# Attention block on eight cores: compression inputs staged by four blocks, queries begun inside the projection pass, attention's tables loaded beside the compression

## The chip, the cores and the metric

The kernel is one program that runs on all 8 cores of one Trainium2 chip. Each core reads the whole sequence, builds the keys and values of all 16384 tokens for itself, and computes queries, attention and the feed-forward part for its own 2048 tokens (16 chunks of 128). The cores exchange nothing. The metric is the device time of the slowest core in microseconds (us).

## The reference, cut to what matters

```python
u = rms_norm(h, norm_mix_pre[l])
(q_n, kc_n, vc_n, ks_n, vs_n, kw_n, vw_n, g_n,
 q_s, k_s, v_s, gate_a, gate_b) = jnp.split(u @ w_in[l], IN_OFFSETS, axis=-1)
kc = compress_kv(kvr(kc_n), cmp_pos_k[l], cmp_w1_k[l], cmp_w2_k[l])
vc = compress_kv(kvr(vc_n), cmp_pos_v[l], cmp_w1_v[l], cmp_w2_v[l])
o_a = nsa_attention(q_n, kc, vc, ks_n, vs_n, kw_n, vw_n, g_n, bias_nsa)   # compressed, selected, window
o_b = swa_sink_attention(q_s, k_s, v_s, attn_sinks[l], bias_swa)
y = sigmoid(gate_a) * (o_a @ w_up_nsa[l]) + sigmoid(gate_b) * (o_b @ w_up_swa[l])
h = h + rms_norm(y @ w_out[l], norm_mix_post[l])
h = h + rms_norm(jnp.square(relu(rms_norm(h, ...) @ w_mlp_in[l])) @ w_mlp_out[l], norm_mlp_post[l])

def compress_kv(kv, pos, w1, w2):          # blocks of 32 tokens, one every 16, 2 groups of 64 columns
    kb = kv.reshape(b, s // 16, 16, g, d)
    blocks = concatenate([kb[:, o:o + n_cmp] for o in range(2)], axis=2) + pos
    return gelu(blocks.transpose(0, 1, 3, 2, 4).reshape(b, n_cmp, g, 32 * d) @ w1) @ w2
```

## The kernel before, in words

The program runs in stages, and between two of them `end_stage` (L262 holds its waits) lets all five engines meet. This case is about the first three.

**Stage A** (`stage_a`) goes over the sequence in 32 blocks (`tb`) of 512 tokens. SP loads a block of x transposed (`load`, L356, two DMAs of 1 MB, two buffers `xq`). ACT squares it (L417), PE sums the squares (`stat`, L509), ACT makes the root (L424, L428), DVE the normalised block `uT` (L460), and PE multiplies it with the K and V weights (L529, L539, L544, L558). ACT copies the columns that the compression needs out of PSUM (`p_kcn`, `p_vcn`, L444) into `stg`, two instructions of 256 columns each, and SP stores each block to the DRAM tensors `kcnT` and `vcnT` (`store`, L362): two DMAs a block, each of 128 x 4 runs of 128 numbers (256 bytes). Every second block holds a chunk of the core's own: SP then also stores `uT`'s last 128 tokens to `uo_d` (L389) and six small tensors (L373 to L376). POOL casts weights and tables on the side. At `tb == 30` SP loads the first half of the own normalised tokens back as `uq[0]` (L398), into the place of `xq[0]`.

**Stage C** (`stage_c`) makes the queries and the compressed keys and values. 32 query tiles of 8 matmuls of 512 columns (L726) go through four PSUM tiles; ACT (even ones, L661) and DVE (odd ones, L691) scale them into four buffers `qst`, and SP stores each (L627) to `qn_d` or `qs_d`. The second half of the query weights `WQ[1]` (POOL, L598) and of the tokens `uq[1]` (SP, L617) is loaded at the stage's start. Then four passes of the compression follow (keys and values, two groups each): per pass `hidden` has 4 tiles of 16 matmuls (L742), ACT applies the gelu (L679), and the small `second` layer (L755, L761) gives `KC` and `VC`. The input of a pass is loaded by POOL in two DMAs (L638) into `XR` as it lies in DRAM, and then put into the matmul's order `X2` by one instruction of ACT (L660, L664, L669) and one of DVE (L690, L693, L697), each over 128 x 4096 numbers. `X2` has the places of `uq`, so a pass's reordering also waits until the queries, or the pass two before, have read them (`x2_ready`).

**Stage D** (`stage_d`) is the attention, a fixed list of passes (`AttnPlan`), paced by PE (L992, L994, L1009) and ACT's exponentials (L947). At its start POOL sends four small DMAs and clears eight tiles (L859 to L864), ACT's queue loads the first window keys and the three bias tables `BW`, `BS`, `BA` (L854, L938), SP's queue loads the first queries (L874), window values (L878) and the rest. PE's first scores wait for all eight clears, the first window scores for `BW` and `BS`.

The last stages (projections and feed-forward) are not touched.

## Time and profile before

| | |
|---|---|
| three runs, slowest core | 2879.85, 2881.01 (median), 3083.67 us |
| the profiled execution's own time | 2884.36 us |
| its span (core 1, the slowest) and the other cores' | 2882.8 us; 2865.3 to 2881.7 us |
| busy: PE, ACT, DVE, POOL | 2676.5 (93%), 1783.5 (62%), 981.9 (34%), 88.0 us (3%) |
| chain that ended last | PE 81%, DMA 6%, DVE 3%, SP's queue 3%, issue 3%, ACT 2% |
| DMA | 237.07 MB, 216783 packets, 109264 of them under 512 bytes |
| costliest group | L947 ACT, exponentials, x1216, 1170.3 us busy |
| TensorE clock of core 1, mean | 0.964 of 2.4 GHz |

Busy time is the sum of an engine's instructions; the "chain" is followed back from the last instruction to whatever released each step. A tile's name stands with what it was made from (`p_q<-xq,WQ`); `xq` also names `uq` and `X2`, which are views of it. "SPq" and "ACTq" are the two engines' DMA issues, and a landing is counted from an issue to its last byte. The clock is what the throttle granted, 1.00 being 2.4 GHz and 0.50 being 1.2 GHz.

### The profile page before, as it was taken

To read this page: it belongs to the slowest core of one execution; us is meant where nothing else is said; L and a number is where in the kernel's file an instruction comes from. 1 tells how busy PE (TensorE), PEld (TensorE's weight loads), DVE (VectorE), ACT (ScalarE), POOL (GpSimd) and SP (SyncE) were. 2 spreads that over 40 slices of the span, in tenths; PEclk is the share of its full clock that TensorE was granted. 3 is DMA by queue.
4 is the path that set the end of the run, shared out by engine and by line. 5 is a ranking of instruction groups with operands and counts; after the bars stand their busy time and mean duration, and the time that the engine had idled before them with its cause. 6 is when DMAs were issued, how large, how long until landed. Compare 5 with 4: busy or idle time off the path is not lost.

```text
span 2882.8 us, 49270 instructions; the slowest of 8 cores (2865.3 to 2882.8 us)
## 1 busy us (share of the span) xinstructions
PE 2676.5 (93%) x16288; PEld 1448.5 (50%) x16288; DVE 981.9 (34%) x2306; ACT 1783.5 (62%) x1960; POOL 88.0 (3%) x185
## 2 busy tenths in 40 slices
PE   7999986568899999999999999999979998999998
PEld 3555542222343333333333333333337877888887
DVE  4776651334543333331230312121003454223222
ACT  4544430753587889888989888899962433233222
POOL 1000000000100000000000000000000000000000
PEclk9999998786899999999999999999999999999999
DMA  8999967415433322221110000000134444001100
GB/s 229 247 251 245 246 178 159 90 41 80 79 59 65 52 43 32 47 40 35 27 25 8 14 21 3 11 1 8 66 101 166 125 147 146 30 31 39 51 16 30
DMA packets 216783, 237.07 MB, mean 82 GB/s; under 512 B 109264, under 2 KB 194384, under 8 KB 206912
## 3 DMA queue, kind: packets, MB, share of 16 engines
q1 hardware_dynamic: 188512, 167.03, 20.6%
q0 software_dynamic: 27520, 63.85, 12.0%
q8 instruction: 145, 2.38, 0.3%
q10 hardware_dynamic: 512, 3.05, 0.3%
q14 instruction: 94, 0.77, 0.1%
HBM read 223.22 MB, written 73.20 MB: 103 GB/s over the span
## 4 chain that ended last, share of the span: by engine, by line
PE 81%; DMA 6%; DVE 3%; SPq 3%; issue 3%; ACT 2%; DVEq 0%; ACTq 0%
PE psS L992 22%; PE psO L1009 19%; PE pG L1372 5%; PE psS L994 5%; PE pZ L1395 4%; PE pU L1395 4%; PE pG L1286 3%; PE pU L1372 3%; DMA xq<-xb 2%; PE pZ L1311 2%; PE p_v L558 2%; PE p_h L742 2%; DMA qn_d<-qst 2%; PE psM L1035 1%; PE pU L1298 1%
## 5 line engine op out<-in xcount | busy, mean ns | idle before, releaser
L947 ACT ACTIVATE PT<-psS 128x1024 bf16<-128x1024 f32 x1216 | 1170.3, 1012 | 208.6 <-PE psS L994 184.9
L992 PE MATMUL psS<-QA,KT 127*128 127x512 bf16 (+1 forms) x2176 | 668.4, 379 | 2.9 <-ACT PT L947 1.9
L1009 PE MATMUL psO<-PT,VAf 128*128 128x512 bf16 x2176 | 648.5, 379 | 5.0 <-DVE OT L1120 3.5
L1120 DVE CAST OT<-psO 65x512 bf16<-65x512 f32 x128 | 87.9, 687 | 854.4 <-PE psO L1009 836.3
L1009 PEld LDWEIGHTS psO<-PT,VAf 128*128 128x128 bf16 x2176 | 209.9, 98 | 269.7 <-issue 20.7
L992 PEld LDWEIGHTS psS<-QA,KT 127*128 127x128 bf16 (+1 forms) x2176 | 152.9, 96 | 353.4 <-issue 320.6
L460 DVE SCALAR_TENSOR_TENSOR uT<-xq,gn,rs 128x512 bf16<-128x512 f32 x256 | 172.4, 745 | 123.0 <-ACT rs L428 123.0
L417 ACT ACTIVATE sq<-xq 128x2048 bf16<-128x2048 f32 x64 | 122.0, 1915 | 95.7 <-DMA xq<-xb 95.6
L1561 DVE TENSOR_TENSOR GH<-yT 128x512 bf16<-128x512 bf16 x128 | 54.3, 424 | 317.4 <-ACT yT L1477 317.3
L1372 PE MATMUL pG<-u,W1m 128*128 128x256 bf16 x1376 | 158.5, 273 | 0.0
L994 PE MATMUL psS<-BS,ident 128*128 128x512 bf16 x384 | 152.4, 397 | 0.0
L1372 PEld LDWEIGHTS pG<-u,W1m 128*128 128x128 bf16 x1376 | 134.6, 98 | 15.6
L1395 PE MATMUL pZ<-GH,KT 128*128 128x256 bf16 x1024 | 114.4, 273 | 0.0
L1395 PE MATMUL pU<-GH,KT 128*128 128x256 bf16 x1024 | 114.4, 273 | 0.0
L558 PE MATMUL p_v<-WV,uT 128*128 128x128 bf16 (+3 forms) x1024 | 111.5, 267 | 0.0
L1395 PEld LDWEIGHTS pU<-GH,KT 128*128 128x128 bf16 x1024 | 100.2, 98 | 11.6
L1395 PEld LDWEIGHTS pZ<-GH,KT 128*128 128x128 bf16 x1024 | 100.2, 98 | 11.6
L1405 ACT ACTIVATE GH<-pG 128x512 bf16<-128x512 f32 x64 | 38.2, 597 | 107.1 <-PE pG L1286 106.8
L1477 ACT ACTIVATE yT<-pG 128x512 bf16<-128x512 f32 x86 | 51.4, 597 | 84.5 <-PE pG L1372 81.2
L509 PE MATMUL p_st<-sq,ones 128*128 128x512 bf16 x256 | 65.6, 394 | 31.7 <-ACT sq L417 31.7
L947 ACT ACTIVATE PC<-psS 128x1024 bf16<-128x1024 f32 (+1 forms) x80 | 73.5, 938 | 33.9 <-PE psM L1035 24.8
L558 PEld LDWEIGHTS p_v<-WV,uT 128*128 128x128 bf16 x1024 | 83.4, 98 | 19.7
(207 smaller groups left out, 2999.5 us busy)
## 6 DMA issues: line engine op xcount, KB each, us to landing
xq<-xb SPq DMA_DIRECT2D x64, 1024.0 KB, 9.1
w_d<-w_m POOLq DMA_DIRECT2D x64, 256.0 KB, 4.2
xoE<-xT_own SPq DMA_DIRECT2D x8, 1024.0 KB, 5.7
W1m<-w_d POOLq DMA_DIRECT2D x2, 4096.0 KB, 24.5
ht_d<-xoE SPq DMA_DIRECT2D x8, 1024.0 KB, 5.4
KT<-w_d POOLq DMA_DIRECT2D x2, 4096.0 KB, 13.9
QA<-qn_d SPq DMA_DIRECT2D x88, 64.0 KB, 2.5
xoE<-ht_d SPq DMA_DIRECT2D x5, 1024.0 KB, 5.9
```

Source lines behind the costliest of these rows:

```text
L417: ACT.activation(sq[:, 4 * h:4 * h + 4, :], xt[s][:, 4 * h:4 * h + 4, :], AF.Square).then_inc(squared, 1)
L460: DVE.scalar_tensor_tensor(uT[s][:, kc, :], xt[s][:, kc, :], gn[:, 0, kc:kc + 1], rs[s][:], ALU.mult, ALU.mult).then_inc(u_done, 1)
L509: mm = PE.matmul(p_st[:], ones[:], sq[:, kc, :], start=(kc == 0), stop=(kc == 7))
L558: mm = PE.matmul(pv, u[:, kc, 128 * t4:128 * t4 + 128], WV[:, kc, 0:w], start=(kc == 0), stop=(kc == 7))
L947: ACT.activation(probs(ps, pi), psS[q % 2][:, 0:ps.width(pi), :].rearrange("p a c -> p (a c)"), AF.Exp).then_inc(exp_done, 1)
L992: mm = PE.matmul(psS[q % 2][:, h2, :], lhsT, rhs, start=True, stop=not biased)
L994: mm = PE.matmul(psS[q % 2][:, h2, :], ident[:], bias, start=False, stop=True)
L1009: mm = PE.matmul(psO[ps.idx % 2][:], v, pr[:, h2 * 512:(h2 + 1) * 512], start=(i == 0), stop=(i == ps.n - 1))
L1120: DVE.tensor_copy(OT[ps.idx % NOT][0:65, :], psO[ps.idx % 2][0:65, :]).then_inc(evacuated, 1)
L1286: mm = PE.matmul(pG[n % 2][:, a, :], Wg[:, kc, a, fc * 128:(fc + 1) * 128], uE[eb % 2][:, kc, :], start=(kc == 0), stop=(kc == 7))
L1372: mm = PE.matmul(pH[n % 3][:, b, :], W1m[:, kc, hc * 128:(hc + 1) * 128], u2[:, kc, :], start=(kc == 0), stop=(kc == 7))
L1395: mm = PE.matmul(pF[m % 2][:, b, :], W2m[m // 2][:, hc, c0:c0 + 128], hid[:, hc, :], start=(hc == 0), stop=(hc == 31))
```

## The change

**Staging.** `kcnT` and `vcnT` become [128, 16, 1024]: token 16n+r lies at [r, n]. ACT copies a block's 512 columns with one instruction that reads PSUM with a step of 16 numbers and writes 16 runs of 32. Four blocks share a staging buffer; each tensor is stored once per four blocks (keys after blocks 3, 7, ..., values after 1, 5, 9, ..., 29, 31), in one DMA of 128 x 16 runs of up to 128 numbers. That makes 17 stores in place of 64, with about as many runs of 256 bytes. Three staging buffers stand in the places of `KC`, `band` and the first query tile `QA00`, so the clear of `KC` goes and `band` is loaded later.

**Compression inputs.** `x2_load` reads the DRAM tensor straight into the matmul's order (64 x 8 runs of 2 KB a DMA). `XR` and the eight reordering instructions go. Passes 0 and 3 use a tile of their own, `X2a`, passes 1 and 2 `uq[0]` and `uq[1]`, each loaded once its readers are done. The weights `w1` of both passes go to the places of `WQ`.

**Queries.** The order of the tiles is now all 16 with `WQ[0]`, then all 16 with `WQ[1]`. Four of the 32 are made at the end of stage A. `WQ[1]` has the place of `sq` and is loaded once the last sums of squares are done, `uq[1]` at `tb == 31`, once the last `uo_d` store has landed. The buffers `qst` are eight, in the place of `uT`.

**Tables.** After the last query store, in stage C, SP loads `BW`, `BS`, `BA` (in the places of `uT` and `WK`), `band` and `QA00`. In stage D the loads of these go, POOL clears before its DMAs, and PE and DVE wait for each cleared tile only where they use it. ACT's root now writes its logarithm into `rs`, without `lnA`.

```diff
@@ -201,8 +201,8 @@
...
-    kcnT = scratch("kcnT", [128, S])
-    vcnT = scratch("vcnT", [128, S])
+    kcnT = scratch("kcnT", [128, 16, 1024])
+    vcnT = scratch("vcnT", [128, 16, 1024])
...
@@ -278,34 +278,65 @@
...
+        uTw, WKw = sbP("uTw", [128, 8192], BF16), sbP("WKw", [128, 3072], BF16)
...
+        QT = [(4 * half + hp, ob) for half in range(2) for ob in range(4) for hp in range(4)]
+        NQA = 4
+        qst = [uTw[:, 512 * n:512 * n + 512] for n in range(8)]
...
+            sq = WQ[1]
+            uT = [uTw[:, 4096 * i:4096 * i + 4096].rearrange("p (k n) -> p k n", k=8) for i in range(2)]
...
+            stg = [t.rearrange("p (r n) -> p r n", r=16) for t in
+                   (KC[:].rearrange("p g n -> p (g n)"), band[:].rearrange("p i n -> p (i n)"), QA00[:].rearrange("p s n -> p (s n)")[:, 0:2048])]
...
+                if i == 0:
+                    return 2 * (tb // 4) + 1, 128 * (tb // 4), tb % 4
+                m = (tb + 2) // 4
+                return 2 * m, max(0, 128 * m - 64), tb - max(0, 4 * m - 2)
...
-                POOL.memset(KC[:], 0.0).then_inc(init_done, 1)
...
+                POOL.wait_ge(stat_done, 2 * NB)
+                POOL.dma_start(out=WQ[1][:], in_=w_Q.ap()[:, 512:1024].rearrange("(kc p) n -> p kc n", p=128)).then_inc(wq_in[1], 16)
...
@@ -356,12 +388,13 @@
...
-                    s = tb % 2
-                    SP.wait_ge(stg_done, 4 * tb + 4)
                     for i in range(2):
-                        SP.dma_start(out=dst[i][:, :, tb * 32:(tb + 1) * 32, :],
-                                     in_=stg[s][:, i, :].rearrange("p (w n l) -> p w n l", w=4, l=4)).then_inc(stg_out[s], 16)
-                    if s == 1:
+                        if last_of(i, tb):
+                            use, n0, place = group(i, tb)
+                            nn = 32 * place + 32
+                            SP.wait_ge(stg_done, 2 * tb + i + 1)
+                            SP.dma_start(out=(kcnT, vcnT)[i].ap()[:, :, n0:n0 + nn], in_=stg[use % 3][:, :, 0:nn]).then_inc(stg_out[use % 3], 16)
...
+                    if tb == 31:
+                        SP.wait_ge(uo_out, 16 * 16)
+                        SP.dma_start(out=uq[1], in_=uo_d.ap()[:, :, 1024:2048]).then_inc(uq_in[1], 16)
...
@@ -438,13 +472,16 @@
...
-                        if tb >= 2:
-                            ACT.wait_ge(stg_out[s], 32 * (tb // 2))
-                        for b in range(2):
-                            ACT.activation(stg[s][:, i, 256 * b:256 * b + 256].rearrange("p (u n l) -> p u n l", u=2, l=4),
-                                           pp[:].rearrange("p (n u l b) -> p b u n l", u=2, l=4, b=2)[:, b], AF.Copy).then_inc(stg_done, 1)
+                        use, _, place = group(i, tb)
+                        if place == 0 and use >= 3:
+                            ACT.wait_ge(stg_out[use % 3], 16 * (use // 3))
+                        ACT.activation(stg[use % 3][:, :, 32 * place:32 * place + 32], pp[:].rearrange("p (n r) -> p r n", r=16),
+                                       AF.Copy).then_inc(stg_done, 1)
...
@@ -557,6 +597,14 @@
...
+                PE.wait_ge(ln_done, NB)
+                PE.wait_ge(stg_done, 2 * NB)
+                PE.wait_ge(ks_copied, 2 * NB)
+                PE.wait_ge(k2_copied, NB // 2)
+                PE.wait_ge(wq_in[0], 16)
+                PE.wait_ge(uq_in[0], 16)
+                for n in range(NQA):
+                    query(n, p_qa[n])
...
@@ -570,11 +618,9 @@
...
-            WQ.append(sbC("WQ1", [128, 8, 512], BF16))
-            qst = [sbC(f"qst{i}", [128, 512], BF16) for i in range(4)]
-            XR = [sbC(f"XR{i}", [128, 2, 1024, 4], BF16) for i in range(2)]
-            X2 = uq
-            W1 = [sbC("W1_0", [128, 16, 256], BF16)[:], WQ[0][:].rearrange("p k (a n) -> p (k a) n", a=2)]
+            X2 = [sbC("X2a", [128, 8, 1024], BF16)[:], uq[0], uq[1]]
+            X2.append(X2[0])
+            W1 = [w[:].rearrange("p k (a n) -> p (k a) n", a=2) for w in WQ]
...
-                POOL.dma_start(out=WQ[1][:], in_=w_Q.ap()[:, 512:1024].rearrange("(kc p) n -> p kc n", p=128)).then_inc(wq_in[1], 16)
-                for m in range(2):
-                    for i in range(2):
-                        POOL.memset(G[m][i][:], 0.0).then_inc(g_zero, 1)
-                x2_load(POOL, 0)
+                POOL.memset(KC[0:64, :, 1023:1024], 0.0).then_inc(c_zero, 1)
+                for i in range(2):
+                    POOL.memset(G[1][i][:, 511:512], 0.0).then_inc(c_zero, 1)
+                x2_load(0)
+                POOL.wait_ge(q_mm, 16)
                 w_load(0)
-                x2_load(POOL, 1)
                 POOL.wait_ge(q_mm, 24)
+                x2_load(1)
+                POOL.wait_ge(q_mm, 32)
                 w_load(1)
-                for i in range(2, 4):
-                    x2_load(POOL, i)
+                x2_load(2)
+                POOL.wait_ge(h_done, 4)
+                x2_load(3)
...
+                SP.wait_ge(tab_cast, 96)
+                SP.dma_start(out=BW, in_=ntw_d.ap()).then_inc(tab_in, 16)
+                SP.dma_start(out=BS, in_=nts_d.ap()).then_inc(tab_in, 16)
+                SP.dma_start(out=BA, in_=nta_d.ap()).then_inc(ba_in, 16)
+                SP.dma_start(out=band[:], in_=band_in.ap()).then_inc(band_sem, 16)
+                SP.dma_start(out=QA00[0:64, 0, :].rearrange("p (r q) -> p r q", r=4),
+                             in_=qn_d.ap().rearrange("(r d) t -> d r t", d=64)[:, 0:4, 0:128]).then_inc(qa00_in, 16)
...
-                src = (kcnT, vcnT)[kv].ap()[64 * g:64 * g + 64, :].rearrange("p (b u n l) -> p b u n l", b=2, u=2, l=4)
...
+                src = (kcnT, vcnT)[kv].ap()[64 * g:64 * g + 64].rearrange("p (ul b) n -> p b ul n", b=2)
                 for b in range(2):
-                    eng.dma_start(out=XR[i % 2][64 * b:64 * b + 64], in_=src[:, b]).then_inc(x2_in[i % 2], 16)
...
+                    POOL.dma_start(out=X2[i][64 * b:64 * b + 64], in_=src[:, b]).then_inc(x2_in[i], 16)
...
-                for n in range(0, 32, 2):
...
-                    if n >= 4:
-                        ACT.wait_ge(qst_out[n % 4], 16 * (n // 4))
-                    if n == 24:
-                        x2_ready(ACT, 0)
-                        ACT.activation(*x2_order(0, 0), AF.Copy).then_inc(x2_done[0], 1)
-                    ACT.activation(qst[n % 4][:], p_q[n % 4][:], AF.Copy, scale=SCALE).then_inc(q_copied[0], 1)
+                    if n >= 8:
+                        ACT.wait_ge(qst_out[n % 8], 16 * (n // 8))
+                    ACT.activation(qst[n % 8], p_q[n % 4][:], AF.Copy, scale=SCALE).then_inc(q_copied[0], 1)
...
-                    if i in (1, 2):
-                        x2_ready(ACT, i + 1)
-                        ACT.activation(*x2_order(i + 1, 0), AF.Copy).then_inc(x2_done[0], 1)
...
-                    if n == 0:
-                        PE.wait_ge(uq0_in, 16)
-                    if hp == 0 and ob >= 2:
-                        PE.wait_ge(uo_in[ob - 2], 16)
-                    if n in (0, 8):
-                        PE.wait_ge(wq_in[hp // 4], 16)
-                    if n >= 4:
+                    if n == 8:
+                        PE.wait_ge(uq_in[1], 16)
+                    if n == 16:
+                        PE.wait_ge(wq_in[1], 16)
+                    if n >= 8:
                         PE.wait_ge(q_copied[n % 2], n // 2 - 1)
...
+                    POOL.memset(VWj[p][:, 650:714], 0.0).then_inc(d_zero, 1)
+                    POOL.memset(V2j[p][:, 260:324], 0.0).then_inc(d_zero, 1)
+                for g in range(2):
+                    POOL.memset(score[g][:], 0.0).then_inc(d_zero, 1)
+                for g in range(2):
+                    POOL.memset(Mtok[g][:], 0.0).then_inc(d_zero, 1)
+                for p in range(2):
                     for g in range(2):
                         POOL.dma_start(out=QA[p][g][126:127, :, :], in_=b31_in.ap()[:, g]).then_inc(b31_in_qa, 16)
-                for g in range(2):
-                    POOL.memset(VWj[g][:, 650:714], 0.0).then_inc(d_zero, 1)
-                    POOL.memset(V2j[g][:, 260:324], 0.0).then_inc(d_zero, 1)
-                    POOL.memset(score[g][:], 0.0).then_inc(d_zero, 1)
-                    POOL.memset(Mtok[g][:], 0.0).then_inc(d_zero, 1)
...
-                qa_load(0, 0)
                 vw_load(0)
...
             def act():
                 kw_load(ACT, 0)
-                ACT.wait_ge(tab_cast, 96)
-                for table, src_d, table_in in ((BW, ntw_d, tab_in), (BS, nts_d, tab_in), (BA, nta_d, ba_in)):
-                    ACT.dma_start(out=table[:], in_=src_d.ap()).then_inc(table_in, 16)
...
 
-                PE.wait_ge(const_in, 64)
-                PE.wait_ge(d_zero, 8)
+                PE.wait_ge(const_in, 48)
+                PE.wait_ge(band_sem, 16)```

**Where instructions move.** SP's rows at the end of stage A, the last block and what follows, before (`xq_14` and `xq_15` are the tokens `uq[0]` and `uq[1]`):

```order
L398 DMA xq_14<-uo_d 128x8x1024
L389 DMA uo_d<-uT_22 1024x1x128
L362 DMA kcnT<-stg_26 512x1x128
L362 DMA vcnT<-stg_26 512x1x128
L362 DMA kcnT<-stg_27 512x1x128
L362 DMA vcnT<-stg_27 512x1x128
L373 DMA kw_d<-kst_29 64x640
...
L376 DMA v_d<-v2st_35 128x260
L617 DMA xq_15<-uo_d 128x8x512 x2
L627 DMA qn_d<-qst_44 128x512
```

And the same place of the changed kernel (`xq_18` and `xq_19` are `uq[0]` and `uq[1]`; `uTw` holds `qst`, `KC` and `band` are staging buffers here):

```order
L431 DMA xq_18<-uo_d 128x8x1024
L422 DMA uo_d<-uTw 1024x1x128
L434 DMA xq_19<-uo_d 128x8x1024
L396 DMA kcnT<-KC 2048x1x128
L396 DMA vcnT<-band 2048x1x64
L406 DMA kw_d<-kst_26 64x640
...
L409 DMA v_d<-v2st_32 128x260
L677 DMA qn_d<-uTw 128x512 x16
L677 DMA qs_d<-uTw 128x512 x16
L667 DMA WKw<-ntw_d 128x1024
L668 DMA uTw<-nts_d 128x8192
```

The load of `uq[1]` moves from behind the small stores, where stage C begins, to ahead of the last two staging stores; the tables follow the query stores.

ACT's rows in stage C before, from the last query tiles to the end of the second pass:

```order
L660 ACTIVATE xq_14<-XR_48 128x1024x4
L661 ACTIVATE qst_44<-p_q_64 128x512
L661 ACTIVATE qst_46<-p_h_62 128x512
L661 ACTIVATE qst_44<-p_q_64 128x512
L661 ACTIVATE qst_46<-p_h_62 128x512
L662 ACT_TABLE_LOAD
L664 ACTIVATE xq_15<-XR_49 128x1024x4
L679 ACTIVATE G_57<-p_h_61,cb_55 128x512
L679 ACTIVATE G_58<-p_h_62,cb_55 128x512
L679 ACTIVATE G_59<-p_h_63,cb_55 128x511
L679 ACTIVATE G_60<-p_h_61,cb_55 128x511
L669 ACTIVATE xq_14<-XR_48 128x1024x4
```

And of the changed kernel:

```order
L693 ACTIVATE uTw<-p_q_54 128x512
L693 ACTIVATE uTw<-p_h_52 128x512
L694 ACT_TABLE_LOAD
L706 ACTIVATE G_47<-p_h_51,cb_45 128x512
L706 ACTIVATE G_48<-p_h_52,cb_45 128x512
L706 ACTIVATE G_49<-p_h_53,cb_45 128x511
L706 ACTIVATE G_50<-p_h_51,cb_45 128x511
L706 ACTIVATE G_47<-p_h_52,cb_45 128x512
```

The long copies from `XR` are gone from between the query copies and from between the gelu instructions. On PE nothing changes its order except that four query tiles stand before the stage's end.

## Rows read from the trace of the kernel before

**Rows 1.** Stretches of the span: length, busy time by engine (count), PEclk, DMA share, GB/s.
```profile
core 1: us, PE busy (x) PEld busy (x) DVE busy (x) ACT busy (x) POOL busy (x), PEclk, DMA share, GB/s
30.00:180.00 150.00, 149.25 (x973) 85.29 (x972) 107.88 (x198) 79.22 (x104) 3.04 (x14) 1.00 0.89 249
180.00:370.00 190.00, 176.59 (x1106) 97.76 (x1105) 128.36 (x238) 91.24 (x120) 7.21 (x23) 0.99 0.96 246
421.40:429.50 8.10, 0.00 (x0) 0.00 (x0) 1.83 (x6) 0.24 (x1) 0.00 (x0) 0.83 0.20 57
429.50:638.70 209.20, 133.93 (x616) 56.56 (x616) 58.74 (x34) 99.52 (x39) 11.98 (x19) 0.80 0.43 86
638.70:650.00 11.30, 1.12 (x2) 0.21 (x3) 0.00 (x0) 1.88 (x2) 4.13 (x12) 0.63 0.89 300
650.00:720.00 70.00, 58.10 (x199) 18.38 (x200) 31.00 (x114) 23.32 (x27) 6.73 (x13) 0.62 0.55 76
```
**Rows 2.** The chain that ended last, 421 to 650: start, length, what.
```profile
433.89 28.36 DMA qn_d<-qst
...
489.32 3.45 PE p_q L726 x16
...
526.09 13.10 DMA qs_d<-qst
...
604.18 10.86 DVE xq L697
...
629.61 6.92 PE p_h L742 x32
639.92 9.83 DMA BS<-nts_d
```
**Rows 3.** Waits in stage C, 429.5 to 638.7: us in total, times, longest.
```profile
PE p_q L726 <- ACT qst L661: 40.3, 3, 17.6
...
PE p_h L742 <- ACT G L679: 31.4, 3, 13.4
```
**Rows 4.** Time order, PE's first query matmuls in stage C.
```profile
429.54 5.56 PE L726 MATMUL p_q<-xq,WQ 128*128 128x512 bf16 x16 [8.17 <-SPq L262]
```
**Rows 5.** Waits in the span's first 480 us: us in total, times, longest.
```profile
PE p_st L509 <- ACT sq L417: 31.7, 13, 11.1
```
**Rows 6.** SP's DMA issues at the end of stage A, in time order.
```profile
410.40 0.55 SPq L389 DMA_DIRECT2D uo_d<-uT  x1
...
426.45 0.43 SPq L376 DMA_DIRECT2D v_d<-v2st  x1
```
**Rows 7.** DMA queues, 404 to 412: KB each, us to landing.
```profile
xq<-uo_d SPq DMA_DIRECT2D x1, 2048.0 KB, 11.4
uo_d<-uT SPq DMA_DIRECT2D x1, 256.0 KB, 7.0
```
**Rows 8.** SP's queue, 393 to 396: packets, MB, share of 16 engines.
```profile
q1 hardware_dynamic: 2942, 0.74, 109.9%
```
**Rows 9.** L362, the staging stores' issues on SP: ns min/median/max.
```profile
L362 SPq DMA_DIRECT2D kcnT<-stg x32: 524/1392/9522, 40.1 to 413.5; - x32
```
**Rows 10.** L444, ACT's staging copies: ns min/median/max.
```profile
L444 ACT ACTIVATE stg<-p_kcn x64: 365/375/384, 33.3 to 411.3; 128x256 bf16<-128x256 f32 x64
```
**Rows 11.** DMA issues in stage C, 429.5 to 638.7: KB each, median us to landing.
```profile
qs_d<-qst SPq DMA_DIRECT2D x16, 128.0 KB, 2.1
WQ<-w_Q POOLq DMA_DIRECT2D x1, 1024.0 KB, 21.3
```
**Rows 12.** DMA issues at stage D's start, 638.7 to 650: KB each, us to landing.
```profile
VWj<-vw_d SPq DMA_DIRECT2D x2, 162.5 KB, 6.1
...
KWj<-kw_d ACTq DMA_DIRECT2D x1, 160.0 KB, 3.8
```
**Rows 13.** PE's first instructions in stage D, in time order.
```profile
643.60 0.58 PE L992 MATMUL psS<-QA,KC 64*128 64x512 bf16 x1 [5.53 <-POOL Mtok L864]
...
650.02 0.58 PE L992 MATMUL psS<-QA,KWj 64*128 64x512 bf16 x1 [5.30 <-DMA BS<-nts_d]
```

More of the change, by code:

```diff
@@ L315, in stage_a @@
             kw_copied, k2_copied, hv_done = sem("a_kw_copied"), sem("a_k2_copied"), sem("a_hv")
[L316 removed]
+            stg_out = [sem(f"stg{i}_out") for i in range(3)]
             uo_out = sem("uo_out")
@@ L500, in dve @@
                         DVE.tensor_copy(GS[:, j, :], p_v1[:, 1, 384:408]).then_inc(v1_copied, 1)
+                for n in range(1, NQA, 2):
+                    DVE.wait_ge(q_mm, n + 1)
+                    DVE.tensor_scalar(qst[n], p_qa[n][:], SCALE, None, ALU.mult).then_inc(q_copied[1], 1)
             def pe():
@@ L615, in sp @@
             def sp():
-                for ob in range(2, 4):
-                    SP.dma_start(out=uq[1][:, :, 512 * ob - 1024:512 * ob - 512], in_=uo_d.ap()[:, :, 512 * ob:512 * ob + 512]).then_inc(uo_in[ob - 2], 16)
                 for n in range(32):
                     SP.wait_ge(q_copied[n % 2], n // 2 + 1)
-                    q_store(SP, n)
-                for i in range(4):
-                    SP.wait_ge(qst_out[i], 16 * 8)
-            def q_store(eng, n):
+                    q_store(n)
@@ new lines, in sp @@
+                for i in range(8):
+                    SP.wait_ge(qst_out[i], 64)
+                SP.wait_ge(tab_cast, 96)
[5 more added lines that the diff above has]
+                             in_=qn_d.ap().rearrange("(r d) t -> d r t", d=64)[:, 0:4, 0:128]).then_inc(qa00_in, 16)
@@ L775, in pe @@
                         mm.then_inc(c_done, 1)
-                    for done in x2_done:
-                        PE.wait_ge(done, i + 1)
+                    PE.wait_ge(x2_in[i], 32)
                     for nb in range(2):
@@ L1002, in values @@
                         PE.wait_ge(evacuated, ps.idx - 1)
+                    if pi == 0 and ps.kind == "win" and ps.j == ps.g == 0:
+                        PE.wait_ge(d_zero, 4)
                     PE.wait_ge(exp_done, q + 1)
```

127 lines of the change are left out of this document (59 added, 68 removed).

## The prediction, made before the changed kernel ran

> **What bounds the kernel now.** I first read the stretches of the span by engine [rows 1], to see which of the changed stages leaves PE idle. PE does 2676.5 of the 2882.8 us, and in stage A between 30 and 180 it is busy 149.3 of 150 us: nothing is to be had there. From 180 to 370 it is busy 176.6 of 190, beside DMA engines at 0.96. At stage A's end it stands still for 8.1 us. In stage C, 209.2 us long, PE is busy 133.9 us and its clock is 0.80 on the mean, and at stage D's start it does 1.1 us in 11.3. So 75 + 10 us of idleness, and what the low clock costs besides, lie in stage C and just behind it.
>
> The chain in order of time then says what ends these waits [rows 2]: a store of a query tile that takes 28.4 us, another of 13.1 us, DVE's reordering of a compression input (10.9 us), the table `BS` (9.8 us). The waits say it from PE's side [rows 3]: 40.3 us in three waits for `qst` (the copy out of PSUM waits for its buffer, the buffer for its store), 31.4 us in three waits for the gelu, which stands on ACT behind the reordering. Where nothing is late, PE does two query tiles in 3.45 us (at 489.32), 1.73 us for one, and two hidden tiles of 16 matmuls in 6.92 us (at 629.61), 3.46 us for one [rows 2].
>
> **Stage C, rebuilt.** The reordering, eight instructions, goes; its work is done by stage A's copies. 28 query tiles by 1.73 are 48.4 us. 16 hidden tiles by 3.46 are 55.4 us. Stage C ends at 638.7, 2.2 us behind the last hidden tile (629.61 + 6.92 = 636.5): the last gelu, second layer and copy. For the other second-layer groups and the two position products, nine small things, I allow 5 us; each could be nothing or, at most, that tail of 2.2 us. Sum 48.4 + 55.4 + 2.2 + 5 = 111.0 us. PE starts it behind a gap, as now; then its first 16 matmuls took 5.56 us [rows 4] in place of 3.45, so 2 us more: 113.0 us.
>
> What must be on time for this. The copies now have eight buffers: the store of one must land within seven tiles or so, 12 us. Undisturbed ones land in 2.1 us [rows 11], the late ones had 8 MB of other loads issued beside them. Now 2 MB (pass 0's input) run beside the first stores. For what stays of this wait I take 4 us, between 0 and the 13.1 of the mildest late store. `w1` of pass 0 is issued after 16 tiles, 12 of them in stage C, with 27 us to go until it is needed; the same kind of load landed in 21.3 us in the crowded stage [rows 11]. Each further input has at least two passes' tiles or the queries ahead of it. ACT's queue has no long instruction left ahead of a gelu. Stage C then takes 117 us in place of 209.2: **92 us less**.
>
> **Stage A's end.** Four tiles (6.9 us) on PE fill the 8.1 us of the gap [rows 1], in which PE waited for SP's small stores: the last is issued at 426.45 [rows 6]. They cost nothing themselves. But SP's queue has more in it now. `uq[1]` may be issued only when the `uo_d` store has landed: issued at 410.40, landing 7.0 us later [rows 6, 7], and later still, as `WQ[1]` is loaded beside it; I take 419. Its 2 MB land 11.4 us later if they do as `uq[0]` did [rows 7], at 430. Behind it on the queue stand the two staging stores, 2048 runs each, and the six small stores, for which the stage's end waits. 2942 runs of 256 bytes took 1.10 of 3 us on 16 engines [rows 8]: 18 ns each on one engine, so 2.3 us for a store of 2048. 430 + 4.6 + 2.5 for the small ones: about 437 against 429.5, **7.5 us more**. Bounds: 0, if `uq[1]` slips in beside them, and 15, if `WQ[1]` holds it up for its 6.6 us again.
>
> **Stage A's loop.** The staging stores' bytes and runs are the same, in 17 DMAs instead of 64. All 16 bursts stand now behind the load of an even block and ahead of that of an odd one, where before each block had its two small ones. So 1024 runs (1.2 us of 16 engines) move from one side to the other. PE waits only 31.7 us in all for a square that waits for x [rows 5]. `band`'s 0.5 MB leave the crowded stretch, about 2 us at its 246 GB/s [rows 1]. I take **3 us less**, bounds 10 less and 10 more. ACT's one copy of 512 columns with a step of 64 bytes replaces two of 256 with a step of 8 bytes, 0.375 us each [rows 10]: 0.6 us if the step is free, 1.5 if each number took twice as long. Between 180 and 370 ACT is busy under half the time [rows 1], so neither reaches PE.
>
> The Trainium skill (DMA: Bandwidth & Descriptors, Specifications) asks for transfers of at least 512 bytes for line rate; the change gathers four blocks and still stores runs of 256. Its rule speaks against the larger burst. By that rule taken hard, each run costing twice the 18 ns of the row, 17 bursts would hold the engines 39 us longer (an estimate), about 20 of them in the crowded stretch. By the row itself they hold them no longer than today. The trace does not agree with the rule so far: 0.74 MB in 3 us is 247 GB/s [rows 8], the rate of the whole stretch [rows 1].
>
> **Stage D's start.** Now PE gets its first scores 4.9 us after the stage's start, because of the clears, and the window scores at 650.02, 11.3 us after it, because of `BS` [rows 13]. Tables, `band` and the first queries are 3.3 MB, issued after the last query store, with some 60 us of hidden tiles over them; without that cover they cost the 11.3 us again. What is late next are the window keys and values: 3.8 us after ACT's issue, 6.1 us for SP's in today's crowd [rows 12]. I take 4.3 us in place of 11.3: **7 us less** (bounds 4 and 8). In the 70 us behind this PE's clock was 0.62 on the mean, and PE busy for 58.1 us [rows 1]. With a gap of 4 us instead of 12, some of that goes. If all went, PE would save 0.38 x 58, 22 us, but it waits there for DVE's short steps too. I take **3 us less**, bounds 0 and 15.
>
> **Sum.** -92 + 7.5 - 3 - 7 - 3 = -97.5. From the profiled execution's 2884.4 this gives 2786.9. The median of the runs shown is 2881.0, 3.4 lower, so 2783.
>
> **The rivals.**
> 1. The saving is larger. Stage D's head keeps the full clock (12 more), the crowded stretch of stage A loses its 13 us of waits, stage A's end does not grow (7 less). Two of the three: about 2763. For it: PE will have been fed without a break for over 100 us when stage D starts. Against it: its clock was at 1.2 GHz again for the first matmuls after gaps of 8.2 us [rows 4] and 5.5 us [rows 13].
> 2. The stores are late still. The queries now come at full pace with an input and `w1` loads beside them on the same DMA engines, and a store that takes 28.4 us [rows 2] returns, or pass 3's input, issued after pass 0's tiles behind the tables, is late by 10 to 15. Price 15 to 35 us: 2798 to 2818. For it: a DMA of 128 KB did take 13.1 us beside a single 2 MB load (at 526.09) [rows 2]. Against: that load had runs of 16 KB, these have 2 KB.
> 3. The other side: the bursts block SP. SP puts a store's runs on the rings itself, and one of 512 runs already held it for 9.5 us at worst (median 1.4) [rows 9]. If a burst holds it four times as long, the next x load is issued late. 17 bursts by the median's fourfold, 5.6 us, give 95 us: 2878, no change. At 5.7 us a burst the whole saving is gone, and from 9.1 us the kernel is slower by over 2%; at 9.5 us it takes 2945. Against it: such issues were long because the ring was full, not because of their own runs (524 ns at least, for 512).
> 4. The change does not do what it says, since the transfers that were late (query stores) were late for another reason. But the reordering's 31 us of waits go in any case: it falls into rival 2.
>
> **How the numbers follow.** The forecast, 2770 to 2798, 0.60; rival 1 (2750 to 2770) 0.14; rival 2 (2798 to 2823) 0.19; rival 3 0.07, of which 0.05 within 2% and 0.02 slower by more. For this kernel 2%, 58 us, is about what a measurement can tell from no change; the limit is 2823. So faster 0.93, same 0.05, slower 0.02. The range of 8 in 10 leaves out the lower half of rival 1 and the upper part of 2: 2760 to 2814.
>
> **What the changed profile would show.** Stage C 111 to 118 us from its first query tile to stage D, and no wait for `qst` over 5 us; waits above 10 us mean rival 2. The gelu instructions follow their hidden tiles by under 1 us. Stage A's last small store issued near 434, and PE's gap behind its four tiles about 8 us. PE busy 30 to 180 as now; the issue of a 2048-run store above 6 us on the median means rival 3. The window scores 4 to 5 us into stage D. I am wrong if stage C is above 130 us or stage A's loop ends 10 us later.

## The result, and the profile after it

The changed kernel takes 2802.3 us (median of four executions, 2801.8 to 2806.6) against 2881.6: ratio 0.9716, 95% interval 0.9693 to 0.9739 (the two medians divided give 0.9725). **79 us less, 2.8% faster.** The prediction was 2783 (2760 to 2814). All times below are of executions in which both halves of the chip ran at the same clock, unless it is said otherwise.

The stretches of the changed kernel's slowest core, core 0, columns as in [rows 1]: stage A's first part, its crowded part, its end, stage C, stage D's head and what follows it.

```profile
core 0: us, PE busy (x) PEld busy (x) DVE busy (x) ACT busy (x) POOL busy (x), PEclk, DMA share, GB/s
30.00:180.00 150.00, 149.38 (x959) 85.50 (x970) 107.55 (x198) 77.10 (x78) 2.84 (x10) 1.00 0.86 246
180.00:370.00 190.00, 170.71 (x1062) 95.65 (x1075) 123.06 (x228) 85.83 (x85) 7.66 (x21) 0.97 0.91 234
428.30:444.40 16.10, 7.21 (x34) 3.18 (x34) 3.22 (x8) 1.31 (x3) 0.07 (x3) 0.86 0.81 208
444.40:563.80 119.40, 113.67 (x575) 51.12 (x584) 14.45 (x28) 22.24 (x33) 10.55 (x17) 0.95 0.70 154
563.80:570.00 6.20, 2.54 (x6) 0.70 (x7) 0.26 (x1) 1.90 (x3) 4.08 (x12) 0.70 0.56 133
569.00:640.00 71.00, 59.08 (x206) 19.12 (x210) 32.74 (x122) 24.65 (x28) 6.76 (x13) 0.63 0.46 71
```

Stage C is 119.4 us long in place of 209.2 [rows 1], and PE is busy in it for 113.7. But the crowded stretch of stage A went the other way: PE 170.7 us of 190 against 176.6, at a lower DMA share (0.91 against 0.96). Stage A's end is 16.1 us, 7.2 of them query tiles.

The chain that ended last, same core, shows the three places where something is late: stage A's end, the input of compression pass 2, and stage D's head.

```profile
417.64 10.15 DMA uo_d<-uTw
427.86 0.56 SPq L434
428.51 0.62 SPq L396
429.23 8.76 SPq L396
438.30 1.45 SPq L406
...
442.34 1.70 DMA v_d<-v2st
444.22 0.14 issue
444.36 5.70 PE p_q L303 x13
```

```profile
499.43 30.92 DMA xq<-vcnT
530.35 0.62 issue
530.98 9.13 PE p_h L756 x31
...
555.07 6.92 PE p_h L756 x32
...
564.19 3.36 DMA VWj<-vw_d
567.54 0.14 issue
567.68 0.58 PE psS L1002
```

SP stands until 427.86 for the landing of the store into the source of `uq[1]` (L434); the last staging store (L396) then holds its queue for 8.8 us (it has 2048 runs, of 128 bytes), and the small stores come behind it. In stage C, pass 2's input takes 30.9 us, PE waits 4.0 us for it, and its next 31 matmuls take 9.1 us where 32 take 6.9: the clock had fallen. PE's wait, as the profile lists it (us in total, times, longest):

```profile
PE p_h L756 <- DMA xq<-vcnT: 4.0, 1, 4.0
```

There is no wait for `qst` left, and `BS` (9.83 us in [rows 2]) is gone from the chain; the window values (3.4 us) stand in its place.

The slowest cores of the two profiles, stage by stage: A's pass over the blocks to its last value matmul, 421.0 to 428.3 us (+7.3); from there to C's first query 8.5 to 16.0 (+7.5); to C's last hidden tile 206.6 to 117.3 (-89.3); the rest 2246.7 to 2238.8 (-7.9). Sum -82.4, 2882.8 to 2800.4.

The prediction was made on one core. The spans of all eight:

```profile
core 0: 2800.4 us, clock 0.975
core 1: 2789.6 us, clock 0.975
core 2: 2783.5 us, clock 0.976
core 3: 2800.0 us, clock 0.973
core 4: 2799.7 us, clock 0.975
core 5: 2787.4 us, clock 0.976
core 6: 2797.1 us, clock 0.974
core 7: 2773.2 us, clock 0.981
```

Of each neighbouring pair one core is 11 to 24 us behind the other. That alone is not new: in the profiled execution of the kernel before it is 4 to 16 us, and in others of its executions 1 to 25. New is how early it arises. At the end of A's pass the cores of a pair are 11 to 15 us apart, against 3 to 5 before: they reach it at 413.0 to 430.9 us, against 415.9 to 421.5. The mean is 421.7 against 418.7; the time of the kernel is that of the slowest.

### The profile page after: what moved, and what is told of

Same layout as the page of the kernel before. It is cut to its first block, busy times and chain, and to the rows that moved or that the text cites. A ratio compares the mean times of both kernels' runs of the same rounds, so it can differ in the third digit from the quotient of the medians.

```text
span 2800.4 us, 48866 instructions; the slowest of 8 cores (2773.2 to 2800.4 us)
## 1 busy us (share of the span) xinstructions
PE 2653.3 (95%) x16114; PEld 1447.5 (52%) x16288; DVE 939.3 (34%) x2302; ACT 1702.5 (61%) x1892; POOL 87.4 (3%) x183
## 3 DMA queue, kind: packets, MB, share of 16 engines
q1 hardware_dynamic: 189200, 169.91, 21.3%
q0 software_dynamic: 29056, 63.85, 12.1%
## 4 chain that ended last, share of the span: by engine, by line
PE 84%; DMA 5%; SPq 3%; DVE 3%; issue 2%; ACT 2%; DVEq 0%; POOL 0%; ACTq 0%; POOLq 0%
PE psS L1002 22%; PE psO L1021 19%; PE pG L1387 5%; PE psS L1004 5%; PE pZ L1410 4%; PE pU L1410 4%; PE pG L1301 4%; PE pU L1387 3%; PE p_v L598 3%; PE pZ L1326 2%; DMA xq<-xb 2%; PE pU L1313 2%; PE p_st L549 2%; PE psM L1047 1%; SPq L406 1%
## 5 line engine op out<-in xcount | busy, mean ns | idle before, releaser
L1002 PE MATMUL psS<-QA,KT 127*128 127x512 bf16 (+1 forms) x2176 | 668.4, 379 | 3.3 <-ACT PT L957 1.8
L1021 PE MATMUL psO<-PT,VAf 128*128 128x512 bf16 x2092 | 630.1, 379 | 11.5 <-DVE OT L1135 4.9
L1002 PEld LDWEIGHTS psS<-QA,KT 127*128 127x128 bf16 (+1 forms) x2176 | 153.1, 96 | 353.0 <-issue 319.6
L497 DVE SCALAR_TENSOR_TENSOR uTw<-xq,gn,rs 128x512 bf16<-128x512 f32 x256 | 172.4, 746 | 129.4 <-ACT rs L462 129.4
L453 ACT ACTIVATE WQ<-xq 128x2048 bf16<-128x2048 f32 x64 | 120.9, 1909 | 93.7 <-DMA xq<-xb 92.1
L1004 PE MATMUL psS<-uTw,ident 128*128 128x512 bf16 x365 | 145.3, 398 | 0.0
L598 PE MATMUL p_v<-WV,uTw 128*128 128x128 bf16 (+3 forms) x1024 | 111.5, 267 | 0.0
L549 PE MATMUL p_st<-WQ,ones 128*128 128x512 bf16 x256 | 66.5, 401 | 36.9 <-ACT WQ L453 36.9
L460 ACT ACTIVATE rs<-p_st,epst 128x512 f32<-128x512 f32 x32 | 22.0, 687 | 119.6 <-PE p_st L549 119.6
L598 PEld LDWEIGHTS p_v<-WV,uTw 128*128 128x128 bf16 x1024 | 83.4, 98 | 19.8
## 6 DMA issues: line engine op xcount, KB each, us to landing
xq<-xb SPq DMA_DIRECT2D x64, 1024.0 KB, 8.9
w_d<-w_m POOLq DMA_DIRECT2D x64, 256.0 KB, 4.5
xoE<-xT_own SPq DMA_DIRECT2D x8, 1024.0 KB, 5.7
ht_d<-xoE SPq DMA_DIRECT2D x8, 1024.0 KB, 5.9
xoE<-ht_d SPq DMA_DIRECT2D x5, 1024.0 KB, 5.8
```

The source lines that it names most:

```text
L453: ACT.activation(sq[:, 4 * h:4 * h + 4, :], xt[s][:, 4 * h:4 * h + 4, :], AF.Square).then_inc(squared, 1)
L497: DVE.scalar_tensor_tensor(uT[s][:, kc, :], xt[s][:, kc, :], gn[:, 0, kc:kc + 1], rs[s][:], ALU.mult, ALU.mult).then_inc(u_done, 1)
L549: mm = PE.matmul(p_st[:], ones[:], sq[:, kc, :], start=(kc == 0), stop=(kc == 7))
L598: mm = PE.matmul(pv, u[:, kc, 128 * t4:128 * t4 + 128], WV[:, kc, 0:w], start=(kc == 0), stop=(kc == 7))
L1002: mm = PE.matmul(psS[q % 2][:, h2, :], lhsT, rhs, start=True, stop=not biased)
L1004: mm = PE.matmul(psS[q % 2][:, h2, :], ident[:], bias, start=False, stop=True)
```

## The experiments

Theory B: the 2048-run bursts of the staging stores delay the x loads behind them; E: SP's order makes stage A's end late; T: the tables make pass 2's input late. They go with the changed kernel unless it says "before". The runs came in three groups, each on a chip of its own: experiments 1 to 4; 5 to 7 and the first of 8; the second of 8, then 9 and 10. Times are compared inside a group, ratios to the kernel before across groups. The changed kernel was not repeated in the middle group, so small differences there are read from the traces.

**1. The changed kernel again.**

> The changed kernel again, as the yardstick of this group: 2802 us, 0.972 of the kernel before. In its four timed runs so far one core of each neighbouring pair (0 and 1, 2 and 3, 4 and 5, 6 and 7) took 8 to 24 us longer than the other, and which of the two it was changed from run to run. Theory S (shared memory): this split comes back, with 13 us as its usual size. Rival: it was chance, and the cores lie within 6 us.

2803.3 us (2800.7 to 2805.6), ratio 0.9721 (0.9693 to 0.9749). The pairs split again, by 8 to 18 us in the profiled execution, and now cores 1, 2, 4 and 7 were the late ones; in the next it was 0, 3, 4 and 6. At the end of A's pass the pairs are 10 to 15 us apart. In each pair one core loses, and which one it is changes.

**2. Staging stores cut in two.**

```diff
-SP.dma_start(out=(kcnT, vcnT)[i].ap()[:, :, n0:n0 + nn], in_=stg[use % 3][:, :, 0:nn])
+half(i, use, n0, nn, 0)      # rows 0 to 7 now, rows 8 to 15 one block later
```

> Each four-block store of the compression staging (16 rows of 256 bytes per partition, 2048 runs) is cut into two of 8 rows, the second issued one block later, so that every block gets 1024 runs and none 2048. Theory B (bursts): the 7 us that the slowest core's pass over the blocks lost against the kernel before come from single bursts that make the next input load late; half the burst gives back 4 to 8 us, 2794 to 2798 us. Rival S (shared memory): the bytes and runs are the same, the loads late in the middle of the pass stay late: within 2 us of the changed kernel.

2796.3 us (2795.1 to 2796.5) against 2803.3: 7 us less. Theory B's numbers. The crowded stretch of its slowest core, then the x loads in that stretch (KB each, median us to landing) of the changed kernel's core 0 and of this one's core 3:

```profile
180.00:370.00 190.00, 180.93 (x1134) 101.16 (x1133) 131.37 (x243) 91.67 (x90) 7.23 (x23) 0.98 0.98 248
```

```profile
xq<-xb SPq DMA_DIRECT2D x28, 1024.0 KB, 12.1
```

```profile
xq<-xb SPq DMA_DIRECT2D x31, 1024.0 KB, 9.3
```

A load lands after 9.3 us, as in the kernel before, not 12.1, and the engines move 248 GB/s instead of 234. It is so on every core: medians of 9.2 to 9.6 us in the kernel before, 10.4 to 12.3 in the changed one and its repetition, 9.3 to 10.3 here. The bytes and runs are the same. That the bursts left the engines idle at other times, since a load may only be issued when its buffer is free, fits the lower rate, but is argued. The Trainium skill (DMA: Bandwidth & Descriptors, Queues, rings and completion order) says that an engine takes the descriptors of one queue in their order; the x loads and the stores are both on SP's, and the landing times agree. The pass ends at 409.0 to 416.6 us over the cores, mean 413.2, where the repeated changed kernel had 415.5 to 430.8, mean 421.9. That is also 5.5 us earlier than before the change (418.7), and the cores of a pair are 3 to 5 us apart there, as before the change, and not 10 to 15. The latest core gained 14.2 us there, but its span fell by 4.4 only (2794.7 against 2799.1): it gave back 1.2 at stage A's end, 5.3 in stage C, where pass 2's input came late (65.8 us of hidden tiles against 61.5), and 3.3 behind it.

**3. No staging stores.** The kernel leaves out the stores of the compression's inputs, so its keys and values are not the right ones; it reads `uo_d` in their place, in the same shape.

> Leaves out the stores of the compression staging; the compression reads its 4 x 2 MB from the stored normalized queries' input instead, in the same shape. Takes 8.4 MB in 32768 runs of 256 bytes out of the pass over the blocks. At the 238 GB/s of its middle that would be 35 us of transfer, but PE stood idle there for only 20 us between 30 and 390 us. Both theories B and S expect a gain here, which is their upper bound: the pass 10 to 18 us shorter, the end of the stage 7 us earlier as the last store's 8.8 us hold of SP is gone, together 2777 to 2790 us. Rival (the loads' own bytes and the indicator and table copies set the middle): the pass keeps its length and only the end's 7 us go: 2795 us.

2786.4 to 2790.7 us, 2787 in the middle: 16 us less. The pass ends at 402.8 to 412.5, mean 406.7: the stores cost it 15 us in all, and 9 of those were the size of the bursts. The pairs are 3 to 6 us apart at the end of the pass, and 8 to 15 us in span. So the bursts make the wide split inside the pass (this and experiment 2). The split of the spans is not theirs: the kernel before has it too. The landing time alone does not measure the gain: without any staging store an x load still lands after 8.4 to 11.1 us (median of each core), while PE waits for squares fell to 0 to 5.9 us between 180 and 370, from 8 to 19 in the changed kernel.

**4. `uq[1]` from POOL's queue.**

```diff
-SP.dma_start(out=uq[1], in_=uo_d.ap()[:, :, 1024:2048])   # tb == 31
+POOL.wait_ge(uo_out, 16 * 16)
+POOL.dma_start(out=uq[1], in_=uo_d.ap()[:, :, 1024:2048])
 POOL.dma_start(out=WQ[1][:], ...)
```

> The second half of the query input is loaded from POOL's queue instead of SP's, so that SP does not stand from 417.6 to 427.9 us behind the landing of the last store into its source, and the last stores of the staging go out before the small ones are ready. Theory E (SP's order makes the stage end late): the stage ends when its four queries are copied, near 437 instead of 444 us: 7 us less, 2795 us. Rival 1: the store of 1024 runs holds SP for 8.8 us wherever it stands and the small stores queue behind it: 0 to 3 us less, 2799 to 2802 us. Rival 2: POOL's load lands later, query 8 waits for it, and the gain is given back.

2803.8 to 2807.9 us: nothing gained, and by none of the three mechanisms expected. SP was free at 434 us. The chain of its core 3:

```profile
417.46 8.84 DMA uo_d<-uTw
...
426.88 0.92 POOL xq L380
427.79 18.31 POOLq L262
446.10 0.14 issue
```

L262 is the drain at a stage's end. POOL stood in it for 18.3 us; the load of `WQ[1]`, a casting load on its own queue issued at 427.79, landed 17.8 us later. So the drain seems to wait for what POOL's queue has under way. In the changed kernel the same load was issued at 410.80 and held nobody; this edit put it behind POOL's wait for `uo_d`. The experiment took one late end away and made another. It does say one thing of theory E: the last small store was issued at 433.67 instead of 442.34, but landed 9.1 us later instead of 1.7, beside the two loads. So with those loads there, freeing SP brought the last landing from 444.0 to 442.8 only. (The staging store that follows another one held SP for 5.0 us here; it has 2048 runs and not the 1024 of the expectation.)

**5. The same without that fault.** `uq[1]` goes to ScalarE's queue, and `WQ[1]` is loaded by POOL at stage C's start.

> The second half of the query input is loaded from ScalarE's queue, and the second half of the query weights is loaded from POOL's queue at the start of the second stage instead of the end of the first. The run with both on POOL's queue showed POOL's end of stage held until the weights had landed (18.3 us), while SP was free at 434 us. Theory E2 (two things end the stage: SP behind the store into its source, and POOL until its casting load has landed): with both gone the stage ends when the small stores have landed, 438 to 440 us for a pass that ends at 428 us, 4 to 6 us less: 2797 to 2799 us. Rival: the second half of the input now lands beside the last stores, which come later for it, and the stage's end stays 16 us behind the pass: 2803 us.

2790.3 to 2793.2 us, and 2825.4 once. From the pass's end to C's first query the slowest core takes 13.4 us, the others 9 to 13, instead of 16 to 18 (experiment 1). The chain of the stage ends in the last small store's landing:

```profile
431.44 7.05 DMA v_d<-v2st
```

Two things were moved, the input's load and that of the weights, and the run does not separate them. The run's ratio, 0.9737 (0.9682 to 0.9792), carries the one high execution; without it 2791.9 to the 2876.5 of the kernel before on that chip is 0.9706. The stage's end is shown by the trace; the gain in time is only shown with the others, in 9.

**6. Tables behind pass 2's input.**

```diff
 SP.wait_ge(tab_cast, 96)
+SP.wait_ge(x2_in[2], 32)
 SP.dma_start(out=BW, in_=ntw_d.ap())
```

> Attention's three tables, the band and the first query tile are loaded beside the compression as in the changed kernel, but only after the input of its third pass has landed (SP waits for it). In the changed kernel that input was issued at 498.7 us beside the tables, took 30.9 us, and PE stood 4.0 us for it. Theory T (the tables share the DMA engines with it): it lands by 515 us, the 4.0 us wait and the slow first matmuls behind it go, 4 to 6 us less than the changed kernel's 2803 us: 2797 to 2799 us; the tables still land before attention begins at 564 us. Rival (the input's own short pieces, w1v and the casting queue make it late): it lands after 520 us in any case, and nothing changes: 2802 to 2804 us.

2792.6 and 2821.1 us: too far apart to show 4 to 6 us. By the trace, theory T. SP's first table on core 4, the slowest:

```profile
515.45 0.32 SPq L668 DMA_DIRECT2D WKw<-ntw_d  x1
```

So the input had landed 18 us after its issue, not 31; no core waits for it, and all sixteen hidden tiles come at full clock (59.4 to 59.5 us for the sixteen on every core, against 61.5 to 67.2): from C's first query to its last hidden tile 110.7 us on the slowest core, against 117.3.

**7. All queries in stage C** (`NQA = 0`).

> All 32 query tiles in the second stage, none at the end of the projection pass, everything else as in the changed kernel. Theory E (the first stage's end is set by SP's stores, not by PE): the end of the first stage stays where it is, 16 us after the pass over the blocks, and the second stage grows by four tiles of 1.8 us: 7 us more than 2803 us, 2810 us. Rival (PE's four tiles lengthen the stage's end as much as they shorten the next): no change, 2803 us.

2803.1 to 2807.1 us, ratio 0.9755 (0.9738 to 0.9772) against 0.9716 to 0.9721. That is some 10 us more, but the intervals overlap a little, and the chips differ: the size is not settled. The trace says theory E. On its cores 4 to 7, which ran at the usual clock, the stage's end is 16 to 18 us as with the four tiles in it, so at A's end they are free; in C they take 6.6 us more (57.1 us from the first query to the last on the mean core, against 50.5).

**8. Two on the query stores' waits.** First the changed kernel with four `qst` buffers instead of eight.

> The query tiles of the second stage go through four staging buffers instead of eight. In the kernel before, with four, PE waited 40.3 us for them; in the changed kernel a query store lands after 4.3 us in the middle of all and 11.5 us at most, a tile comes every 1.8 us. Theory Q (the waits came from the input loads that shared the engines with the stores, and the buffers only cover what is left): four buffers cover 7 us, only the stores beside the input loads wait, 2 to 5 us more than 2803 us. Rival (the eight buffers removed the waits): 15 us more or above, 2818 us.

2793.3 to 2798.1 us, ratio 0.9720 (0.9703 to 0.9738), as for the changed kernel: no loss that the intervals can show. PE waits for the copies into `qst` for at most 1.1 us on any core, and on the slowest not at all; its waits in stage C are one of 1.3 us for pass 2's input and one of 0.9 us:

```profile
PE p_h L756 <- DMA xq<-vcnT: 1.3, 1, 1.3
...
PE p_vo L775 <- DVE VCf L731: 0.9, 1, 0.9
```

The wait for pass 2's input is shorter than the 3.7 us of core 7 in experiment 1, and theory T accounts for it: here the first table went out 9.5 us behind that input (504.57 against 495.1), there 1.9 us. After this gap of 1.3 us the clock stayed at 1.00. Then the other way round, the kernel before with its loads later:

```diff
+POOL.wait_ge(q_mm, 12)
 x2_load(POOL, 0)
+POOL.wait_ge(q_mm, 16)
 w_load(0)
+POOL.wait_ge(q_mm, 20)
 x2_load(POOL, 1)
```

> The kernel before, with one thing changed: POOL's loads for the compression (two inputs and the first layer's weights, 5.2 MB) are issued behind query 12, 16 and 20 instead of at the second stage's start. Four query buffers, inputs and all else as before. Theory Q (the 40.3 us that PE waited for query buffers came from loads that shared the DMA engines with the stores): the waits fall to 5 to 15 us, 25 to 35 us less than the kernel before, 0.988 to 0.991 of it. Rival 1 (it takes eight buffers): less than 10 us. Rival 2 (the loads now come late for the compression): the waits go, and PE waits as long for the first reordered input.

2868.0 to 2873.0 us, ratio 0.9955 (0.9941 to 0.9970): 13 us less than the kernel before, not 25 to 35. Waits of its slowest core in 426 to 560:

```profile
PE p_q L729 <- ACT qst L664: 23.1, 4, 17.2
PE p_h L745 <- ACT G L682: 13.1, 1, 13.1
...
PE p_q L729 <- DVE qst L694: 6.8, 1, 6.8
```

40.3 us [rows 3] became 29.9. PE's rows behind its three longest waits for `qst`, the wait in brackets, say where these lie:

```profile
446.98 3.61 PE L729 MATMUL p_q<-xq,WQ 128*128 128x512 bf16 x16 [3.38 <-ACT qst L664]
486.98 3.35 PE L729 MATMUL p_q<-xq,WQ 128*128 128x512 bf16 x8 [6.82 <-DVE qst L694]
511.00 5.01 PE L729 MATMUL p_q<-xq,WQ 128*128 128x512 bf16 x16 [17.23 <-ACT qst L664]
```

Only the first falls beside `WQ[1]` and the 2 MB of inputs, which the change moves into stage A. The other two, 24.1 us, come behind the delayed loads, issued between 454.6 and 477.3: the waits moved with the loads. So the loads make the stores late, and with the changed kernel's loads four buffers are enough. Whether that is for their smaller number and wider spacing, or for their runs of 2 KB in place of 16 KB, no run separates.

**9. The three edits together** (2, 5, 6), and the changed kernel beside it.

> The changed kernel as the yardstick of this chip. The chips differ: the kernel before took 2882 us on one and 2876 us on another. Expected: 0.972 of the kernel before.

> Three edits on the changed kernel together: the staging stores cut in two over two blocks, the second half of the query input on ScalarE's queue with the second half of the query weights loaded in the second stage, the tables behind the third pass's input. Alone they gave 7 us (spread stores), about 5 us (ScalarE's queue, by the stage's end: 9 to 13 us behind the pass instead of 16 to 18) and 4 to 6 us (no 4 us wait, no lower clock behind it). Theory (three separate stretches, sums add): 15 to 18 us less than the changed kernel of this group. Rival (attention's first stretch at the lower clock takes back what comes early, as 2 us of the spread stores' gain were): 8 to 12 us less.

The changed kernel: 2799.2 to 2803.6, ratio 0.9716 (0.9699 to 0.9733). The three edits: **2782.4 to 2785.9, ratio 0.9657 (0.9641 to 0.9672)**, 17 us less. It is faster than both kernels, and 99 us below the one before by the ratio. Stretches of its slowest core, the same as for the changed kernel above:

```profile
180.00:370.00 190.00, 177.81 (x1104) 98.10 (x1103) 128.00 (x237) 89.83 (x90) 6.80 (x23) 0.98 0.99 245
420.40:432.50 12.10, 7.24 (x34) 3.13 (x32) 3.22 (x8) 1.20 (x2) 0.00 (x0) 0.93 0.80 219
432.50:545.20 112.70, 111.67 (x584) 50.47 (x584) 14.29 (x27) 22.36 (x33) 11.49 (x18) 0.98 0.81 172
545.20:551.00 5.80, 2.31 (x6) 0.52 (x6) 0.43 (x1) 1.88 (x2) 4.07 (x12) 0.64 0.57 129
551.00:620.00 69.00, 56.41 (x199) 18.34 (x199) 31.61 (x116) 23.73 (x27) 6.74 (x13) 0.62 0.47 73
```

Slowest core against slowest core of the repeated changed kernel: pass 420.4 against 432.7 us, A's end 12.1 against 17.2, C's tiles 110.7 against 117.2, the rest 2240.9 against 2235.0. That is -12.3, -5.1, -6.5 and +5.9. Of the 5.9, 3.7 are in two waits of the gates' matmuls, behind attention, for stored inputs (7.3 + 7.3 us against 5.4 + 5.5). On the mean of the eight cores the rest is 3.3 us longer; why, no run shows. The clock in stage D's head takes nothing back: 0.62, as in the kernel before.

**10. Tables in stage D again.**

> Attention's three tables are loaded from ScalarE's queue at the start of attention, as in the kernel before; all else as in the changed kernel. Two effects with opposite signs. The compression's third input no longer shares the engines with 4 MB of tables: its wait of up to 4 us and the clock's drop behind it go, 4 to 6 us less. Attention's first loads share them again: the kernel before needed 7.5 us more from the compression's end to the end of all. Theory (the tables' place gave the 7.5 us): 2 to 4 us more than the changed kernel. Rival (the first scores wait for their own loads anyway and the 7.5 us came from the memsets moved behind and the query tile): 3 to 6 us less.

2805.2 to 2813.6 us, 2805.8 in the middle, against 2802.3 (up to 2803.6) of the repeated changed kernel: 3.5 us more, as the theory had it. Its chain, core 3:

```profile
546.28 6.92 PE p_h L752 x32
556.56 10.56 DMA uTw<-nts_d
567.36 0.58 PE psS L1001
```

The tables (2.8 MB, and not the 4 MB of the expectation) stand in the chain again for 10.6 us, as `BS` in [rows 2]. From the last hidden tile to the end it takes 11.5 us more than in the repeated changed kernel on the mean of eight cores (16.4 from slowest to slowest, 2251.4 against 2235.0). Stage C gets back 5.0 on the mean (6.4 from slowest to slowest, 110.8 against 117.2). So loading the tables beside the compression gave 11.5 us in D and took 5.0 in C through pass 2's input, and experiment 6 keeps the one without the other.

## Why the prediction was right or wrong

- **The number.** 2802.3 us lies in the stated range (2760 to 2814) and above the forecast proper (2770 to 2798). The mechanism held in stage C, and the loop and stage D's clock did not come out.
- **Stage C, 92 us less: right.** It took 119.4 us for 117. Its 4 us for store waits were not used, as none came, and 6.5 us came that it did not have: pass 2's input, 4.0 us of wait and 2.5 of a lower clock. "Each further input has at least two passes' tiles or the queries ahead of it" is the sentence that failed (experiment 6 shows it): pass 2's input could be issued only behind the last query, beside `w1v` and 3.3 MB of tables, band and first queries, 30.9 us before it landed.
- **Stage A's end, 7.5 us more: right in size, by terms that were each off.** 7.5 was measured. The `uo_d` store landed at 427.8 instead of 419, but was issued 7.2 us later, as the loop was; from its issue it took 10.2 us where 8.6 were reckoned. The last staging store held SP for 8.8 us where 2.3 were reckoned. On the other side the 11.4 us for `uq[1]`'s own landing are not in the path, as SP only issues it. That the errors cancel is luck. SP's place in the chain is shown; experiment 5 brings 3 to 7 us back, with two loads moved, and experiment 4 shows that SP's order alone is not all of it.
- **Stage A's loop, 3 us less: wrong.** It took 7.3 us more on the slowest core, 3.0 more on the mean core, inside the bounds given. The step that failed is "1024 runs (1.2 us of 16 engines) move from one side to the other": the cost was put down as engine time of the runs moved, and it is the delay of the load behind 2048 of them, 9.3 us to landing become 12.1. Halving the burst gave back 9 us on the mean core and 14 on the latest (experiment 2). Rival 3 looked at this place but for the wrong thing, the issue's hold on SP: the median issue of a burst took 0.55 us.
- **The rule of 512 bytes** (the Trainium skill, DMA: Bandwidth & Descriptors, Specifications), weighed there, was not what told: with the runs unchanged, their grouping alone made 9 us (experiments 1 and 2).
- **Stage D, 7 + 3 us less: the first right, the second absent.** The window scores came 3.9 us into the stage (4.3 reckoned), but the clock behind it stayed at 0.63 (0.62 before). From the last hidden tile to the end it was 7.9 us less, not 10.
- **The slowest core.** The sum was made on one core's trace, and the time is that of the latest of eight. At the end of A's pass the two cores of a pair are 7 to 15 us apart in the changed kernel and its two repetitions, 3 to 5 in the kernel before, and 3 to 5 and 4 to 9 with the bursts halved (experiments 2 and 9). The spans of a pair differ in the kernel before as well (1 to 25 us). The Trainium skill (HBM Reference, Specifications (TRN2)) says that the two cores of a pair share their memory's bandwidth; the split inside the pairs agrees. That the sharing makes it, no run here isolates.
- **The rivals.** 2802 us is at the head of rival 2's stretch (2798 to 2823), not in the forecast's own (to 2798), and for half of its reason: no store was late, but an input was, by 4 us and not 10 to 15, and it was pass 2's and not pass 3's. The 19 us that are missing from the forecast are the loop (10.3), pass 2's input less the unused store wait (2.7), the D term (2.1), and some 4 us by which the median of the kernel before lies under its profiled execution while that of the changed one does not (2802.3 and 2801.9).
- **The signs.** Of what the profile was to show, stage C (119.4 for 111 to 118), the last small store's issue (442.3 for 434) and the window scores (3.9 for 4 to 5) missed, the first and the last by little; the issue's delay is the loop's 7.3 us for the most part. No wait for `qst`, the gap of 8.8 us behind the four tiles and the short issues of the bursts came as said. The loop ended 7.3 us later, under the 10 named as a sign of error.

## What to carry to other kernels

Where loads on a queue set the pace, look at the largest store between two of them and not only at the bytes of all: spread a gathered store over the blocks in which the next is gathered. When a transfer is moved to where "engines are free", list everything that is issued there with it and which of it is needed first, and make the rest wait for that one. And reckon with the slowest of the cores, not with one.

## What the runs showed of the hardware

- POOL's drain at a stage's end was held for 18.3 us behind the issue of a casting load of 1 MB that landed after 17.8.
- A burst's issue takes 0.55 us on SP. When a store of 2048 runs followed another one directly it took 3.1 to 5.1 us (the last of stage A over the cores of experiments 4 and 5), and 8.5 to 10.3 us with a load of 2 MB issued just ahead of both (the changed kernel).
- In stage C of the changed kernel and its variants, gaps of 1.3 and 1.5 us left PE's clock at 2.4 GHz, and gaps of 2.2 to 4.3 us brought it to 1.2 GHz for the next matmuls, which lost 1.3 to 2.5 us by it (an estimate: what stage C took over 110.7 us, less the gap). The length of a gap alone does not decide: in the second run of experiment 8 a gap of 3.4 us left it at 2.4 GHz (1.00 from 446.9 to 450.0), and one of 6.8 us did not (0.51).
- ACT's copy out of PSUM with a step of 64 bytes took 0.59 us for 512 columns; with a step of 8 bytes it had taken 0.375 us for 256.
